# Delta rule: the larger of two decays as a sum of positive parts on GpSimd, and the start of the block solve (Z) on GpSimd

**Profiler page.** One profiled execution on the slowest core, in us unless ns is written; L12 is line 12 of the kernel. 1 busy time (PEld: TensorE's weight loads), 2 busy tenths in 40 slices (PEclk: granted clock), 3 DMA queues, 4 the chain that ended last, 5 costly groups with the idle time before them and its releaser, 6 DMA issues.

```text
span 4174.3 us, 38907 instructions
## 1 busy us (share of the span) xinstructions
PE 3489.0 (84%) x11382; PEld 1845.0 (44%) x11382; DVE 2684.9 (64%) x5552; ACT 1356.8 (33%) x3747; POOL 1216.6 (29%) x1228
## 2 busy tenths in 40 slices
PE   7888978999887888889988887877788787777877
PEld 2344435844335666666544432322233364322222
DVE  3756454858666888636788469677555446887444
ACT  1132120003433555413343333333333232433333
POOL 0001100001005656502343333433444101444432
PEclk9888989999898999989999999999999998999999
DMA  5523314653521112055999999999999714999998
GB/s 220 201 81 136 127 61 160 233 202 131 194 79 37 54 54 66 23 232 229 411 398 412 402 414 418 402 421 421 405 416 416 285 55 188 413 421 409 422 421 358
DMA packets 169765, 1088.29 MB, mean 261 GB/s; under 512 B 16432, under 2 KB 45488, under 8 KB 51152
## 3 DMA queue, kind: packets, MB, share of 16 engines
q0 software_dynamic: 112608, 820.04, 47.9%
q1 hardware_dynamic: 56944, 265.77, 17.2%
HBM read 1075.19 MB, written 10.55 MB: 260 GB/s over the span
## 4 chain that ended last, share of the span: by engine, by line
PE 34%; DVE 29%; DMA 18%; issue 10%; POOL 6%; ACT 4%; DVEq 0%; POOLq 0%; SPq 0%; ACTq 0%
PE bank L199 20%; DMA arena<-in_uv,arena 16%; DVE arena L3066 6%; PE bank L3017 5%; POOL arena L3049 5%; ACT arena L211 3%; DVE arena L443 2%; PE bank L1620 2%; DVE arena L561 2%; DVE arena L217 1%; DVE arena L221 1%; DVE arena L2129 1%; DMA arena<-in_w_rows 1%; DVE arena L216 1%; PE bank L2154 1%
## 5 line engine op out<-in xcount | busy, mean ns | idle before, releaser
L3017 PE MATMUL bank<-arena 128*128 128x512 f32 x3072 | 1489.4, 619 | 355.5 <-ACT arena L211 352.5
L211 ACT ACTIVATE arena<-arena 128x1 f32<-128x1 f32 (+5 forms) x2639 | 872.5, 331 | 2039.7 <-DVE arena L3066 1128.5
L199 PE MATMUL bank<-arena 128*128 128x256 f32 (+4 forms) x4640 | 1294.8, 438 | 70.2 <-ACT arena L211 33.2
L3066 DVE CUSTOM_DVE_ANT_0 arena<-arena 128x1024 f32<-128x1024 f32 x768 | 941.6, 1226 | 611.4 <-DMA arena<-in_uv,arena 572.3
L3049 POOL DMA_INDIRECT arena<-in_uv,arena x768 | 797.0, 1038 | 1249.7 <-PE bank L3017 825.7
L3017 PEld LDWEIGHTS bank<-arena 128*128 128x128 f32 x3072 | 546.7, 192 | 1270.5 <-ACT arena L211 822.1
L199 PEld LDWEIGHTS bank<-arena 128*128 128x128 f32 (+2 forms) x4640 | 801.8, 195 | 552.0 <-issue 426.4
L211 ACT ACTIVATE arena<-bank 128x512 f32<-128x512 f32 (+4 forms) x306 | 160.7, 525 | 519.7 <-PE bank L199 321.2
L443 DVE CUSTOM_DVE_ANT_0 arena<-arena 128x1024 f32<-128x1024 f32 x192 | 241.1, 1256 | 33.5 <-DMA arena<-in_w_rows 21.8
L626 POOL TENSOR_SCALAR arena<-arena 128x1 f32<-128x1 f32 (+3 forms) x48 | 18.1, 377 | 661.7 <-ACT arena L211 469.1
L561 DVE SCALAR_TENSOR_TENSOR arena<-bank,arena 128x508 f32<-128x508 f32 (+2 forms) x248 | 159.0, 641 | 8.8
(11 more groups left out here) (255 smaller groups left out, 2600.6 us busy)
## 6 DMA issues: line engine op xcount, KB each, us to landing
arena<-in_w_rows SPq DMA_DIRECT2D x50, 1024.0 KB, 4.9
arena<-in_w_in SPq DMA_DIRECT2D x16, 2048.0 KB, 8.0
arena<-in_wq SPq DMA_DIRECT2D x14, 2048.0 KB, 8.4
arena<-in_dn_w SPq DMA_DIRECT2D x12, 2048.0 KB, 10.1
arena<-in_w_up SPq DMA_DIRECT2D x11, 2048.0 KB, 8.3
arena<-in_dn_wo SPq DMA_DIRECT2D x8, 2048.0 KB, 11.2
arena<-in_w_rows POOLq DMA_DIRECT2D x14, 1024.0 KB, 6.1
arena<-decay_rest SPq DMA_DIRECT2D x56, 256.0 KB, 5.0
```

The costliest lines, as they stand in the source:

```text
L199: t = p.e.matmul(out, l, r, start=(i == 0), stop=(i == n - 1))
L211: return a().activation(out, in_, f, **kw)
L3017: t = p.e.matmul(by[half], m["dg"][ee % 4], m["uv"][r][:, 1024 + 512 * half:1536 + 512 * half], start=(ee == 0), stop=(ee == 127))
L3066: v().tensor_tensor_reduce(self.spare, uv[:, 0:1024], m["ht"][n % 2], 1.0, 0.0, ALU.mult, ALU.add, m["acts"][:, ee:ee + 1]).then_inc(*V.up ...
```

**Old kernel.**

| | us |
|---|---|
| median of 3 runs | 4178.76 (4173.37 to 4178.9) |
| profiled execution, own time | 4176.0 |
| its span | 4174.3 |
| the delta rule's 16 steps and what drains behind them | from 1262.5 to about 1778 |

**Task.**

```
gc = cumsum(g);  decay = exp(where(incl, gc_i - gc_j, -inf));  kk = k k^T
a = eye + where(strict, kk * decay * beta_i, 0)
sol = triangular_solve(a, [v * beta, k * beta * exp(gc)])      # u, w
v_new = u - w S;   o = (q * exp(gc)) S + (incl: q k^T * decay) v_new
S = S * exp(g_last) + (k * exp(g_last - gc))^T v_new
```

**Patch.** ACT computes the differences with Relu in place of Identity, so that of the two at each place one is zero (or both are). GpSimd adds them, in round 10 of the step before, where DVE took the maximum in round 12; ACT's exponential goes from round 0 to round 12 of the step before. Z goes from DVE (round 4) to GpSimd (round 5), and PE's product of it from round 6 to round 7. DVE's first part of the substitution goes from round 7 to round 9. The second direction's state (or norm) goes from round 10 to round 7. V times beta stays where it is.

```diff
--- before.py
+++ after.py
@@ -1945,7 +1945,7 @@
     def sp_decay(self, s, m, k):
         ab = "ab"[k % 2]
         if k > 1:
-            s.wait_ge(*self.V.of("pr.min", k - 2))
+            s.wait_ge(*self.G.of("pr.min", k - 2))
         if k > 3:
             for d in range(2):
                 s.wait_ge(*self.G.of("pr.tri", self.pair_of(d, k - 4), d))
@@ -2012,8 +2012,8 @@
                 products(0)
             if r == 5:
                 self.banks.give(("pr.k", k), V.of("pr.P", k))
-            if r == 6:
-                p.wait_ge(*V.of("in.Z", k))
+            if r == 7:
+                p.wait_ge(*self.G.of("in.Z", k))
                 b = self.banks.take(p, "in.ab", k)
                 p.e.matmul(b, m["block"], m["prod"], start=True, stop=True).then_inc(*P.up("in.ab", k))
             if r == 11:
@@ -2028,23 +2028,43 @@
             x, (g, c) = (m["F"][k % 2] if d else m["E"][k % 4]), divmod(k, 4)
             a.wait_ge(*self.D.of(f"pg{d}{'ab'[k % 2]}.in", k))
             for h in range(4):
-                t = (a() if h == 0 else a.e).activation(x[:, H4[h]], x[:, H4[h]], ACT.Identity,
+                t = (a() if h == 0 else a.e).activation(x[:, H4[h]], x[:, H4[h]], ACT.Relu,
                                                        bias=m["GC"][:, d, c, 4 * g + h:4 * g + h + 1], scale=-1.0)
                 t.then_inc(*(self.A.up("pr.d", k, d) if h == 3 else self.A.up("pr.dh")))
-        E = m["E"][k % 4]
+
+        def decays(k):
+            E = m["E"][k % 4]
+            a.wait_ge(*self.G.of("pr.min", k))
+            act(a, E, E, ACT.Exp, scale=-1.0).then_inc(*self.A.up("pr.e", k))
         for r in range(self.ROUNDS):
-            if r == 0:
-                if k == 0:
-                    differences(0, 0)
-                    differences(0, 1)
-                a.wait_ge(*self.V.of("pr.min", k))
-                act(a, E, E, ACT.Exp, scale=-1.0).then_inc(*self.A.up("pr.e", k))
+            if r == 0 and k == 0:
+                differences(0, 0)
+                differences(0, 1)
+                decays(0)
             if r in (8, 9) and k < 15:
                 differences(k + 1, r - 8)
+            if r == 12 and k < 15:
+                decays(k + 1)
             yield
 
     def pool_prep(self, g_, m, k):
+
+        def summed(k):
+            E = m["E"][k % 4]
+            for d in range(2):
+                g_.wait_ge(*self.A.of("pr.d", k, d))
+            g_().tensor_tensor(E, E, m["F"][k % 2], ALU.add).then_inc(*self.G.up("pr.min", k))
         for r in range(self.ROUNDS):
+            if r == 0 and k == 0:
+                summed(0)
+            if r == 10 and k < 15:
+                summed(k + 1)
+            if r == 5:
+                g_.wait_ge(*self.V.of("in.AC", k, 1))
+                for d in range(2):
+                    t = g_().tensor_tensor(m["prod"][:, 256 * d:256 * d + 256].rearrange("p (h j r) -> p h j r", h=4, j=8),
+                                           bc(m["AC"][:, d], 2, 8), bc(bc(m["start"][:, 4 * d, :], 1, 4), 3, 8), ALU.mult)
+                    t.then_inc(*(self.G.up("in.Z", k) if d else self.G.up("in.Z0")))
             if r == 1:
                 g_.wait_ge(*self.D.of("masks.in", 0))
                 g_.wait_ge(*self.V.of("pr.A", k))
@@ -2056,29 +2076,20 @@
 
     def dve_prep(self, v, m, k):
 
-        def larger(k):
-            E = m["E"][k % 4]
-            for d in range(2):
-                v.wait_ge(*self.A.of("pr.d", k, d))
-            v().tensor_tensor(E, E, m["F"][k % 2], ALU.max).then_inc(*self.V.up("pr.min", k))
         for r in range(self.ROUNDS):
             if r == 0:
-                if k == 0:
-                    larger(0)
                 self.dve_products(v, m, k, 0)
             if r == 4:
                 self.dve_products(v, m, k, 1)
-                for part in range(3):
+                for part in range(2):
                     self.dve_block(v, m, k, part)
-            if r == 7:
+            if r == 9:
                 self.dve_substitute(v, m, k, 0)
             if r == 10:
                 self.dve_substitute(v, m, k, 1)
                 self.dve_substitute(v, m, k, 2)
             if r == 12:
                 self.dve_substitute(v, m, k, 3)
-                if k < 15:
-                    larger(k + 1)
             yield
 
     def dve_products(self, v, m, k, part):
@@ -2107,12 +2118,7 @@
             v.wait_ge(*self.A.of("bt.r", 1))
             for d in range(2):
                 v().tensor_tensor(m["AC"][:, d], raw[:, :, ::-1] if d else raw, m["BR"][:, d, c, 4 * g:4 * g + 4, :], ALU.mult
-                                  ).then_inc(*V.up("in.AC"))
-        if part == 2:
-            for d in range(2):
-                t = v().tensor_tensor(m["prod"][:, 256 * d:256 * d + 256].rearrange("p (h j r) -> p h j r", h=4, j=8),
-                                      bc(m["AC"][:, d], 2, 8), bc(bc(m["start"][:, 4 * d, :], 1, 4), 3, 8), ALU.mult)
-                t.then_inc(*(V.up("in.Z", k) if d else V.up("in.Z0")))
+                                  ).then_inc(*V.up("in.AC", k, d))
 
     def dve_substitute(self, v, m, k, part):
 
@@ -2389,7 +2395,7 @@
                     norm(g - 1, 2 + d)
                 if r == 6 and self.second_visit(k, d):
                     output(d)
-                if r == (7, 10)[d]:
+                if r == 7:
                     if st < 3:
                         state(d)
                     else:
```

**Outcome.** The kernel needs nearly the same time, 0.24% more.

The changed kernel takes 4184.28 us (median of 20 runs, 4178.82 to 4192.23), the kernel before, measured beside it, 4177.63 us (20 runs: 19 from 4169.08 to 4180.30, and one of 5441.19 that the ratio leaves out). The ratio is 1.0024, with a 95% interval of 1.0018 to 1.0029: about 10 us slower. The two medians by themselves are 6.65 us apart, or 0.16%, a little less than the interval says. I had said 4179 and no change that can be told; the interval lies around the bound of 0.2% that I had set for "slower". The time lies inside my range, but a difference of this kind needs a cause, and the steps of the prediction had none.

The account below looks back on a forecast made before the run. Bound: a chain changing between DVE and TensorE, neither full, with DVE held by GpSimd over SBUF. Steps 3 to 14 -1.05 us, ahead of the loop +1.15, sum +0.1: 4176.1 profiled, 4179 us median; range 4160 to 4192.

Parts of the forecast that it names:

- R of level 3: Start of a step on DVE: without L2063 ahead of it, R (L2185) moves up by about 1.25 us.
- Z: Two GpSimd instructions after the reduction's result, 1.45 us with the gap, hidden because the level 5 mask is still in time.
- R of level 6, 2.6 us sooner: Late in a step like 7, before the tail: R starts at 1495.75 instead of 1498.34, 2.6 us gained.
- Holds: Substitution on DVE: each GpSimd instruction lets one pair through; holds and the moved part give back 2.25 of 2.6 us.
- Behind it nothing changes: After W of level 6, at 1503.15 instead of 1503.49: nothing further changes, so step 7 gains 0.35 us.
- The kinds of step: Steps 7 to 10: 0.35 us shorter, 0.6 longer, 0.1 shorter, 0.5 shorter; three such groups give -1.05 us.
- Ahead of the loop: Serial part before the loop: sum 1.27 instead of 0.69 us, Z 1.45 instead of 0.88, together +1.15 us.
- The slower one: Rival: GpSimd's queue becomes the tail, the copy takes the sum's hold, push-back adds; some 13 us, 4192; chance 0.2.
- The faster rival: Substitution meets no more GpSimd instructions than now; 29 us gained over 15 steps, 4150, or partly 4164; chance 0.25.
- Relu loads no table: Rival said the opposite, on ScalarE: Relu loads two tables a step, 0.5 us a step, 4186; chance 0.05.

Follow-up runs that it names:

- e5: Changed kernel plus three unread 512-column products ahead of each step's first transposes, except steps 0 to 2, 6, 10 and 14: 4172.37 us, ratio 0.9994 to the kernel before.
- e7: Changed kernel with only the substitution's first part (part 0) back in round 7: ratio 1.0020 to the kernel before.
- e4: Changed kernel with both moved rounds put back (substitution's first part in 7, second state or norm in 10): ratio 0.9991 to the kernel before.
- e2: Kernel before with only the sum moved to GpSimd (Relu, exponential in round 12), all else in old rounds: ratio 0.9984 to the kernel before.
- e9: Kernel before with only Z moved to GpSimd (round 5) and its block product in round 7: 4163.9 us, ratio 0.9972 to the kernel before.
- e3: Changed kernel with the maximum back on DVE in place of GpSimd's sum; Z and the moved rounds stay: ratio 1.0022 to the kernel before.
- e6: Changed kernel with only the second state or norm back in round 10: ratio 1.0061 to the kernel before.
- e8: e2 with GpSimd's V times beta issued in round 8 instead of 10: ratio 0.9983 to the kernel before.
- e1: Changed kernel plus three unread 512-column products ahead of the first transposes of each step but step 0: 4180.0 us, ratio 1.0010 to the kernel before.

**Why the prediction was right, and where it was not.**

**R of level 3.** Right. It starts 0.82 us after the step's start (1607.44 against 1606.62), where L2063 had kept it until 2.00, 1.2 us sooner; I had said 1.25.

**Z.** Right: two in 1.33 us (1.45 said), behind the reduction; the mean of one is 626 ns. Hidden too: inside the loop TensorE has no wait for Z, and four for a mask L2223, 0.8 us at most.

**R of level 6, 2.6 us sooner.** Half right: 21.50 us after the step's start where it was 22.86, 1.36 sooner. The missing 1.2 us are lost in the first 3 us of the step, at half clock. In e5, with the clock kept, R starts at 20.40 (1493.48 in a step that began at 1473.08); I had said 20.27.

**Holds.** Right, and the kernel as a whole shows it. All 112 instructions of that line together, changed kernel and kernel before:

```profile
L2135 DVE TENSOR_TENSOR arena<-arena 128x56 f32<-128x56 f32 (+6 forms) x112 | 61.8, 551 | 3.9
```

```profile
L2129 DVE TENSOR_TENSOR arena<-arena 128x56 f32<-128x56 f32 (+6 forms) x112 | 50.7, 453 | 3.8
```

That is +11.1 us, 0.7 a step. From R of level 6 to W of level 6 it is 7.44 us (1628.12 to 1635.56); I had 7.4.

**"Behind it nothing changes".** This is the step that failed. The tail of the step went as forecast; what it does to TensorE did not. R of level 6 comes sooner, so TensorE is through sooner with all that can stand behind it, and then has to wait out a tail that had become longer: 3.27 us, where it was 0.98. I followed the chain and didn't ask what the engine that waits does, though one of my own rows had a step with a clock of 0.95. The clock falls, and the next step's head pays about 1.2 us, in nine of ten such heads. By the profile, steps 3 to 14 take 379.2 us against 373.8 before and 372.8 forecast; in e5 367.7. So the clock costs 11.5 us, and without it the steps would have been 5 us below my forecast. (Steps 0 to 2, the same program in both, took 1.7 us more in e5's profile, so such sums are good to a microsecond or two.) That the measured 4184 lies as near to 4179 as it does is in part luck: a cost of 11.5 us that I had left out stands against steps that are 5 us better than I had them.

**The kinds of step.** I had said 30.4, 31.4, 30.2 and 31.6 for steps 7 to 10. The changed kernel has 32.91, 32.23, 32.70 and 30.58; e5, with the clock kept in the first three (0.94 in the fourth), 30.56, 31.30, 30.50 and 30.57. Three of the four were right to 0.3 us in what the order of the instructions does. The fourth was mis-sized: I took -0.5 us between -1.4 and +0.25, and it was -1.5. R of level 6 comes 20.42 us after that step's start, where it came at 24.18, and the tail is 2.3 us longer (7.43 us; 5.15 before). Both moved rounds are needed for it: with part 0 put back R comes at 22.07 (step 6 of e7), with both put back at 23.88 (e4). It isn't the clock, since e5 has the same length at 0.94.

**Ahead of the loop.** +1.15 us said; 1.0 by the profile (17.23 us from the first differences to the first W, 16.24 before).

**Rivals.** The slower one, 4192, was the nearest in time but not in mechanism: the copy takes no hold (0.19 us), and there GpSimd's four instructions aren't pushed back (1.27, 2.23 and 1.27 us beside DVE's small ones). The Trainium skill, "SBUF — State Buffer", section "Who interferes with whom", has the first one hold the pair against either engine. The trace agrees for GpSimd as the loser only beside DVE's long instructions, in the first steps (in step 10 of the changed kernel two triangles take 1.95 us where they take 1.36 in its tail). The faster rival did not come: program order did put the sum in the tail. Relu loads no table: there is one load in the stage, as before.

**The size.** The profiles account for less than the timing. The whole delta rule is 546.6 us against 541.7 in the kernel before: 4.9 us (1.0 ahead of the loop, 1.8 in steps 0 to 14, the rest in the last step and behind it), where the ratio says 7.5 to 12. The profiled execution of the changed kernel also has 5.0 us more ahead of the rule and 4.3 behind it, in instructions that are the same; those stretches vary by some 9 us from profile to profile over all kernels of the study, so one profile of each can't tell whether a part of that is real. For most experiments rule and ratio agree within 2 us (e2 -6.2 and -6.7, e9 -11.0 and -11.7, e3 +9.4 and +9.2); for the changed kernel, e5, e6 and e7 the ratio is 4 to 8 us above the rule. That remainder stays open; the difference of the two medians, 6.65 us, lies between the rule's 4.9 and the ratio's 10.

**What to carry to other kernels.**

A chain of waits tells what a longer or shorter stretch costs on the chain; ask also what the waiting TensorE does meanwhile, since here a gap that grew from 1 to 3 us cost at the head of the next stretch what the moved instruction had saved. Where a stage is cut by such gaps, a few products without use in the gap, and only there, are a cheap test and nearly a cure. And with two engines sharing the memory, count the instructions of the one that stand beside the other's chain: in these runs their number set the holds, not which instruction was held (e7), and moving two of them in time moved the holds along (e8).

**What the runs showed of the hardware.**

The granted clock depends on the length of TensorE's wait less sharply than I would have thought. Ahead of ten comparable step heads, typical waits of 0.5 to 1.0 us left the clock full in all of them (the kernel before, e1, e5, e8, e9; ahead of step 15 up to 1.9 us), waits of 2.0 us in eight, nine and four of ten (e2, e7, e4), 2.3 us in four (e3) and 3.3 us in one and two (the changed kernel, e6). Each count is from a single profiled execution. The length of the wait doesn't decide alone: the same 1.6 us ahead of steps 6, 10 and 14 left 1.00 in the changed kernel and 0.76 to 0.78 in e5. What else decides stays open.

It also shows that a product which nobody reads can be worth more than it costs: the ten groups of three that e5 adds (11442 matmuls in its profile, two records for each, where the changed kernel has 11382) bring back 12 us.
